# Keys transposed by DMA from the second pass on, and the state updates of a pass grouped on two column halves

**Trace summary.** One profiled execution on the slowest core, in us unless ns is written; L12 is line 12 of the kernel. 1 busy time (PEld: TensorE's weight loads), 2 busy tenths in 40 slices (PEclk: granted clock), 3 DMA queues, 4 the chain that ended last, 5 costly groups with the idle time before them and its releaser, 6 DMA issues.

```text
span 317.7 us, 6115 instructions; the slowest of 8 cores (315.5 to 317.7 us)
## 1 busy us (share of the span) xinstructions
PE 295.1 (93%) x1890; PEld 150.0 (47%) x1890; DVE 226.9 (71%) x371; ACT 189.7 (60%) x414; POOL 97.2 (31%) x103
## 2 busy tenths in 40 slices
PE   0499999999998999999999899999999999999991
PEld 0374445554463455654443354555444445554451
DVE  3558746896669849897968583889963845787664
ACT  2637536754595678667417957787408856564245
POOL 1994001131580021243027232242105040332053
PEclk9999999999999999999999999999999999999998
DMA  6999999998234014258784942741553111000625
GB/s 158 202 171 158 166 163 168 231 177 231 85 131 135 0 43 160 61 142 186 188 163 125 306 124 84 198 127 45 140 117 134 66 66 68 2 1 19 221 82 228
DMA packets 28879, 41.87 MB, mean 132 GB/s; under 512 B 10088, under 2 KB 18928, under 8 KB 28464
## 3 DMA queue, kind: packets, MB, share of 16 engines
q1 hardware_dynamic: 23808, 29.37, 30.9%
q0 software_dynamic: 4752, 11.77, 21.6%
q10 hardware_dynamic: 288, 0.35, 0.4%
HBM read 38.10 MB, written 10.95 MB: 154 GB/s over the span
## 4 chain that ended last, share of the span: by engine, by line
PE 87%; DMA 7%; DVE 2%; issue 2%; POOLq 1%; ACT 0%; another core or an unknown queue 0%; POOL 0%; DVEq 0%; ACTq 0%; SPq 0%
PE ps L652 49%; PE ps L662 17%; PE ps L822 8%; DMA X<-x_all 4%; DMA w_in_bf<-w_in_l 3%; PE ps L1009 2%; PE ps L648 2%; PE ps L882 1%; PE ps L845 1%; PE ps L889 1%; PE ps L878 1%; PE ps L837 1%; PE ps L628 1%; PE ps L747 1%; PE ps L1164 1%
## 5 line engine op out<-in xcount | busy, mean ns | idle before, releaser
L652 PE MATMUL ps<-hT,w_in_bf 128*128 128x512 bf16 x752 | 172.0, 379 | 1.6 <-ACT f L767 1.0
L652 PEld LDWEIGHTS ps<-hT,w_in_bf 128*128 128x128 bf16 x752 | 71.5, 98 | 83.2 <-issue 4.9
L682 POOL TENSOR_TENSOR X<-X,fg_sb 128x1024 f32<-128x1024 f32 x14 | 34.2, 2449 | 79.8 <-ACT xs L587 67.5
L587 ACT ACTIVATE xs<-X 128x1024 bf16<-128x1024 f32 x31 | 32.6, 1051 | 30.9 <-DVE X L671 23.3
L639 ACT ACTIVATE f<-ps 128x512 f32<-128x512 f32 (+1 forms) x34 | 19.6, 581 | 31.9 <-PE ps L652 25.4
L671 DVE TENSOR_TENSOR X<-ps,X 128x512 f32<-128x512 f32 x28 | 18.6, 686 | 24.1 <-PE ps L662 18.8
L662 PE MATMUL ps<-w_out_bf,mixC 128*128 128x512 bf16 (+1 forms) x136 | 34.8, 366 | 0.0
L662 PE MATMUL ps<-w_out_bf,mixG 128*128 128x512 bf16 (+1 forms) x136 | 33.2, 366 | 0.6 <-DMA w_out_bf<-w_out_l 0.6
L822 PE MATMUL ps<-w_v_bf,hT 128*128 128x512 bf16 x128 | 29.4, 379 | 0.6 <-DVE ATm L841 0.6
L640 ACT ACTIVATE f<-f 128x512 f32<-128x512 f32 (+1 forms) x34 | 20.9, 617 | 1.7
L641 ACT ACTIVATE f<-f 128x512 f32<-128x512 f32 (+1 forms) x34 | 20.9, 614 | 1.2
(11 more groups left out here) (177 smaller groups left out, 444.8 us busy)
## 6 DMA issues: line engine op xcount, KB each, us to landing
X<-x_all SPq DMA_DIRECT2D x23, 512.0 KB, 4.9
y<-X SPq DMA_DIRECT2D x14, 512.0 KB, 2.8
w_in_bf<-w_in_l POOLq DMA_DIRECT2D x24, 256.0 KB, 21.2
X<-x_all POOLq DMA_DIRECT2D x4, 512.0 KB, 25.6
w_out_bf<-w_out_l POOLq DMA_DIRECT2D x2, 1024.0 KB, 48.8
X<-gla_in SPq DMA_DIRECT2D x8, 256.0 KB, 4.6
gla_s<-X SPq DMA_DIRECT2D x8, 256.0 KB, 3.7
w_v_bf<-w_v_l POOLq DMA_DIRECT2D x1, 1024.0 KB, 23.2
```

The lines of the kernel that those rows point to most:

```text
L587: op("act", lambda e: e.activation(out=junk.t[:], in_=src.t[:], func=AF.Square, accum_out=st.t[:, 0:1]), 1.15, [src.r], [junk.r, st.r], ke ...
L652: op("pe", lambda e: [e.matmul(out=bank.t[:], lhsT=w_in_bf[:, c, kc, :], rhs=hT.t[:, kc, :], start=(kc == 0), stop=(kc == KC - 1)) for kc ...
L682: op("pool", lambda e: e.tensor_tensor(out=xb.t[:], in0=xb.t[:], in1=fgb.t[:], op=ALU.mult), 2.4, [xb.r, fgb.r], [xb.r], key + 2, fill)
```

**Starting point.**

| what | value |
|---|---|
| median of the runs | 322.3 us (lowest 321.22) |
| profiled execution: its time, its span | 319.36 us, 317.7 us |
| TensorE busy (matmuls) | 295.1 us, 93% of the span |
| VectorE busy | 226.9 us, 71% |
| ScalarE busy | 189.7 us, 60% |
| GpSimd busy | 97.2 us, 31% |
| granted TensorE clock, the 8 cores | 0.993 to 0.997 |

**Task.**

```python
    def step(S, inp):
        qc, kc, vc, gc = inp                         # (B,H,C,DK|DV)
        b = jnp.cumsum(gc, axis=2)                   # cumulative log decay within chunk
        inter = jnp.einsum('bhtk,bhkv->bhtv', qc * jnp.exp(b), S)
        ...
        A = jnp.einsum('bhtk,bhtsk,bhsk->bhts', qc, decay, kc)
        intra = jnp.einsum('bhts,bhsv->bhtv', A, vc)
        b_last = b[:, :, -1:, :]
        S_new = jnp.exp(b_last[:, :, 0, :])[..., None] * S + jnp.einsum(
            'bhsk,bhsv->bhkv', kc * jnp.exp(b_last - b), vc)
        return S_new, inter + intra
```

**Modification.** The key tile `kz` loses its zero columns. In the first pass TensorE still transposes the keys, with one copy out instead of two; from the second pass on two DMA transposes on SyncE's queue write each half of `kz` from `kt`. The state updates of all four chunks are issued as two groups of eight matmuls ahead of the chunk loop: each head has 64 columns of the array and writes its 64 partitions of the result, two chunks share one bank. The running state and its bf16 copy are made for all four chunks ahead of the loop (`Sbf` has six buffers instead of two), and each chunk's output takes the copy kept for it. The memset of `kz` is gone.

```diff
--- before.py
+++ after.py
@@ -461,7 +461,7 @@
         LR = pool("lr", 1, [128, 512], BF16)
         QP = pool("qp", 2, [128, 4, 2, 128], BF16)
         KT = pool("kT", 2, [128, 512], BF16)
-        KZ = pool("kz", 1, [128, 4, 2, 2, 128], BF16)
+        KZ = pool("kz", 1, [128, 4, 2, 128], BF16)
         VT = pool("vt", 6, [128, 512], BF16)
         SG = pool("sg", 2, [128, 4, 512], BF16)
         MC = pool("mixC", 5, [128, 512], BF16)
@@ -472,7 +472,7 @@
         AM = pool("ATm", 2, [128, 4, 128], BF16)
         SF = pool("S", 2, [128, 2, 128], F32)
         SM = pool("Sm", 2, [128, 2, 128], F32)
-        SBF = pool("Sbf", 2, [128, 2, 128], BF16)
+        SBF = pool("Sbf", 6, [128, 2, 128], BF16)
         SQ = pool("sq", 2, [128, 512], BF16)
         PS = _Pool([_Slot(es.enter_context(nc.psum_tensor("ps%d" % i, [128, 512], F32)), "ps%d" % i)
                     for i in range(8)], True)
@@ -546,8 +546,6 @@
                 QP.inits.append(op("dve", lambda e, s=s: e.memset(s.t[:], 0.0), 0.91, [], [_Res()], 1, soft=s.soft))
             op("dve", lambda e: e.memset(rms.t[:], 1.0), 0.17, [], [rms.r], 20)
             op("dve", lambda e: e.memset(rms.t[:, 0:128:LS], 0.0), 0.1, [], [rms.r], 20)
-            for s in KZ.slots:
-                KZ.inits.append(op("dve", lambda e, s=s: e.memset(s.t[:], 0.0), 1.76, [], [_Res()], 6, soft=17.0))
             for b in (qps, kTs, vts):
                 op("dve", lambda e, b=b: e.memset(b.t[:], 0.0), 0.45, [], [b.r], 25)
 
@@ -804,18 +802,20 @@
                         out=qp[p].t[rows, :, hh, :], in0=bank.t[rows, :].rearrange("p (c n) -> p c n", c=4),
                         in1=ebq[p].t[rows, :].rearrange("p (c n) -> p c n", c=4), op=ALU.mult), 0.7,
                        [bank.r, ebq[p].r], [qp[p].r], p0 + 10 + 2 * p)
-            kz = KZ.new()
-            tr = PS.new()
-
-            def trv():
-                return tr.t[:].bitcast(BF16).rearrange("p (c q n) -> p c q n", c=4, q=2)
-            op("pe", lambda e: [e.transpose(out=trv()[:, c, p, :], in_=kt[p].t[:, c * 128:(c + 1) * 128], identity=ident)
-                                for c in range(4) for p in range(2)], 0.61, [kt[0].r, kt[1].r, R_id], [tr.r], p0 + 12)
-            for hh in range(2):
-                cols = slice(hh * 64, (hh + 1) * 64)
-                any_op({"act": (lambda e, hh=hh, cols=cols: e.copy(out=kz.t[:, :, :, hh, cols], in_=trv()[:, :, :, cols]), 0.59),
-                        "dve": (lambda e, hh=hh, cols=cols: e.tensor_copy(out=kz.t[:, :, :, hh, cols], in_=trv()[:, :, :, cols]), 0.45)},
-                       [tr.r], [kz.r], p0 + 12)
+            kz = KZ.new(2)
+            if i < 1:
+                tr = PS.new()
+
+                def trv():
+                    return tr.t[:].bitcast(BF16).rearrange("p (c q n) -> p c q n", c=4, q=2)
+                op("pe", lambda e: [e.transpose(out=trv()[:, c, p, :], in_=kt[p].t[:, c * 128:(c + 1) * 128], identity=ident)
+                                    for c in range(4) for p in range(2)], 0.61, [kt[0].r, kt[1].r, R_id], [tr.r], p0 + 12)
+                any_op({"act": (lambda e: e.copy(out=kz.t[:], in_=trv()), 1.0),
+                        "dve": (lambda e: e.tensor_copy(out=kz.t[:], in_=trv()), 0.8)}, [tr.r], kz.R, p0 + 12)
+            else:
+                for p in range(2):
+                    dma("sp", lambda e, p=p: e.dma_start(out=kz.t[:, :, p, :], in_=kt[p].t[:], transpose=True), _Tslot(kz, p),
+                        [kt[p].r], [kz.R[p]], p0 + 8, 512 * KB)
             vts_ = []
             for t in range(4):
                 bank = PS.new()
@@ -828,6 +828,40 @@
             g_step(2, p0 + 22)
             g_step(3, p0 + 24)
 
+            sus = [PS.new(), PS.new()]
+            for s2 in range(2):
+                op("pe", lambda e, s2=s2: [e.matmul(out=sus[s2].t[hh * 64:(hh + 1) * 64, b * 256 + p * 128:b * 256 + (p + 1) * 128],
+                                                    lhsT=kz.t[:, 2 * s2 + b, p, hh * 64:(hh + 1) * 64],
+                                                    rhs=vts_[2 * s2 + b].t[:, (2 * p + hh) * 128:(2 * p + hh + 1) * 128],
+                                                    start=True, stop=True, skip_group_check=True) for b in range(2) for p in range(2) for hh in range(2)],
+                   0.163 + 0.225 + 0.095, kz.R + [vts_[2 * s2].r, vts_[2 * s2 + 1].r], [sus[s2].r], p0 + 23)
+            befores = []
+            for c in range(4):
+                su, so = sus[c // 2], (c % 2) * 256
+                S0, S0b = state["S"], state["Sb"]
+                befores.append(S0b)
+                S1, S1b = SF.new(), SBF.new()
+                elb = lambda c=c: el.t[:, :, c:c + 1].broadcast_to([128, 2, 128])
+                if S0 is None:
+                    op("dve", lambda e, su=su, so=so, S1=S1, elb=elb: e.tensor_tensor(
+                        out=S1.t[:], in0=su.t[:, so:so + 256].rearrange("p (a n) -> p a n", a=2), in1=elb(), op=ALU.mult), 0.45,
+                       [su.r, el.r], [S1.r], p0 + 24 + c)
+                else:
+                    tm = SM.new()
+                    op("dve", lambda e, su=su, so=so, tm=tm, S0=S0: e.tensor_tensor(
+                        out=tm.t[:], in0=su.t[:, so:so + 256].rearrange("p (a n) -> p a n", a=2), in1=S0.t[:], op=ALU.add), 0.45,
+                       [su.r, S0.r], [tm.r], p0 + 24 + c)
+                    mul = lambda e, tm=tm, S1=S1, elb=elb: e.tensor_tensor(out=S1.t[:], in0=tm.t[:], in1=elb(), op=ALU.mult)
+                    any_op({"pool": (mul, 0.75), "dve": (mul, 0.45)}, [tm.r, el.r], [S1.r], p0 + 24 + c)
+                if not (last and c == 3):
+                    any_op({"act": (lambda e, S1=S1, S1b=S1b: e.copy(out=S1b.t[:], in_=S1.t[:]), 0.42),
+                            "dve": (lambda e, S1=S1, S1b=S1b: e.tensor_copy(out=S1b.t[:], in_=S1.t[:]), 0.3)},
+                           [S1.r], [S1b.r], p0 + 24 + c)
+                else:
+                    dma("sp", lambda e, S1=S1: [e.dma_start(out=gla_p_d.rearrange("(pr hh) k v -> hh k pr v", hh=2)[hh],
+                                                            in_=S1.t[hh * 64:(hh + 1) * 64, :, :]) for hh in range(2)],
+                        _Late(S1), [S1.r], [], p0 + 60, 128 * KB, n=2, out=True, cost=0.8)
+                state["S"], state["Sb"] = S1, S1b
             mg = []
             for c in range(4):
                 kc_ = p0 + 24 + 9 * c
@@ -841,34 +875,7 @@
                 op("dve", lambda e, at=at, am=am: e.tensor_tensor(out=am.t[:], in0=at.t[:].rearrange("p (h n) -> p h n", h=4),
                                                                   in1=maskP.unsqueeze(1).broadcast_to([128, 4, 128]), op=ALU.mult), 0.7,
                    [at.r, R_cb], [am.r], kc_)
-                su = PS.new()
-                op("pe", lambda e, su=su, c=c, v=v: [e.matmul(out=su.t[:, p * 128:(p + 1) * 128], lhsT=kz.t[:, c, p, hh, :],
-                                                              rhs=v.t[:, (2 * p + hh) * 128:(2 * p + hh + 1) * 128],
-                                                              start=(hh == 0), stop=(hh == 1)) for p in range(2) for hh in range(2)],
-                   0.39, [kz.r, v.r], [su.r], kc_ + 1)
-                S0, S0b = state["S"], state["Sb"]
-                S1, S1b = SF.new(), SBF.new()
-                elb = lambda c=c: el.t[:, :, c:c + 1].broadcast_to([128, 2, 128])
-                if S0 is None:
-                    op("dve", lambda e, su=su, S1=S1, elb=elb: e.tensor_tensor(
-                        out=S1.t[:], in0=su.t[:, 0:256].rearrange("p (a n) -> p a n", a=2), in1=elb(), op=ALU.mult), 0.45,
-                       [su.r, el.r], [S1.r], kc_ + 1)
-                else:
-                    tm = SM.new()
-                    op("dve", lambda e, su=su, tm=tm, S0=S0: e.tensor_tensor(
-                        out=tm.t[:], in0=su.t[:, 0:256].rearrange("p (a n) -> p a n", a=2), in1=S0.t[:], op=ALU.add), 0.45,
-                       [su.r, S0.r], [tm.r], kc_ + 1)
-                    mul = lambda e, tm=tm, S1=S1, elb=elb: e.tensor_tensor(out=S1.t[:], in0=tm.t[:], in1=elb(), op=ALU.mult)
-                    any_op({"pool": (mul, 0.75), "dve": (mul, 0.45)}, [tm.r, el.r], [S1.r], kc_ + 1)
-                if not (last and c == 3):
-                    any_op({"act": (lambda e, S1=S1, S1b=S1b: e.copy(out=S1b.t[:], in_=S1.t[:]), 0.42),
-                            "dve": (lambda e, S1=S1, S1b=S1b: e.tensor_copy(out=S1b.t[:], in_=S1.t[:]), 0.3)},
-                           [S1.r], [S1b.r], kc_ + 1)
-                else:
-                    dma("sp", lambda e, S1=S1: [e.dma_start(out=gla_p_d.rearrange("(pr hh) k v -> hh k pr v", hh=2)[hh],
-                                                            in_=S1.t[hh * 64:(hh + 1) * 64, :, :]) for hh in range(2)],
-                        _Late(S1), [S1.r], [], kc_ + 10, 128 * KB, n=2, out=True, cost=0.8)
-                state["S"], state["Sb"] = S1, S1b
+                S0b = befores[c]
```

**Forecast.** The prediction took TensorE as the bound: 1.35 us of key transposes plus 1.3 to 1.8 us of state updates, together 2.6 to 3.1 us off 322.3 us, less 0.3 us for the new order, gave 319.8 us, range 317.3 to 323.0.

**Outcome.** New time over old: 0.993, so faster.

The kernel after takes 318.37 us (median of 15 runs, 317.56 to 319.55), the kernel before 320.69 us over the 15 runs that are to be compared with them (322.3 us was the median of the first three). The ratio is 0.993, 95% interval 0.9908 to 0.9951: faster by 0.7%, or 2.3 us.

A forecast was written before the change was run, and what follows sets the result against it.

The forecast's parts named there:

- a gain of 2.8 us less 0.3: Whole kernel: transposes and state updates together save 2.6 to 3.1 us; 0.3 us is taken off for the new order.
- within 2%, slightly faster: Whole kernel: a time within 2% of the kernel before got chance 0.88; the point forecast was 319.8 us from 322.3.
- TensorE bounds the kernel, so its work comes off the time: Chain of waits: 87% of the span is TensorE work, back to back in the third pass, so savings there shorten the time.
- The key transposes of three passes are worth 1.35 us: Last three passes: key transposes leave TensorE, eight at 0.45 us per pass, 1.35 us in all.
- Column halves take 1.3 to 1.8 us off the state updates: State updates, 3.5 us over sixteen chunks: neighbouring matmuls on column halves run side by side, saving 1.3 to 1.8 us.
- the ratio of the decode's updates: Decode updates, 512 columns on column halves: four took 0.55 us against 0.86 us for full ones, 36% less.
- The DMA transposes are covered by TensorE's work, and their queue is no danger: Between keys and state updates: 10.4 us of projections cover the six new transposes (3.7 us median at twice the size) and queue delay.
- The queue's danger: Input-load queue: late transposes stall TensorE some 3 us in each of three passes, about 329 us; slower by over 2%: 0.07.
- The new order gives or takes about a microsecond, here 0.3 us lost: All engines: the scheduler's new order can give or take about a microsecond; 0.3 us is taken off the gain.

**Why the prediction held in its number and missed in two of its steps.**

The prediction was 319.8 us with a range of 317.3 to 323.0, from 322.3 us and a gain of 2.8 us less 0.3. Measured were 318.37 us and a gain of 2.3 us against 320.69 us. The forecast (within 2%, slightly faster) held. That the number came out so near is in part luck. The gain is a difference of two larger numbers of which the prediction knew only part: TensorE finished 4.8 us sooner, and the tail behind it, from the start of its last group of matmuls to the end, grew from 7.5 to 10.5 us.

- *TensorE bounds the kernel, so its work comes off the time.* Right for the work: with only the work of the key transposes put back and the order kept, the kernel took 319.96 us, 1.6 us more than 318.37. But of the 4.8 us by which TensorE was done sooner, only 1.8 us came off the spans.
- *The key transposes of three passes are worth 1.35 us.* Right: in the same run the last matmuls came 1.4 us later.
- *Column halves take 1.3 to 1.8 us off the state updates.* This step failed: the saving was 0.7 us. It took the ratio of the decode's updates, four matmuls of 512 columns, as a percentage, where part of it is a fixed price for each group. By the spacing in the traces a group of sixteen such matmuls with its edges costs 0.66 us, one of eight 0.44 and one of four 0.33, where four with zero columns cost 0.22. From these three numbers a matmul on a column half costs an estimated 0.0275 us, half of the 0.055 us of a full one, and each group 0.22 us on top, at its two edges. So inside a group the pairing is the ideal one, and a group gains only beyond eight matmuls. That was so in three of the four passes. Put alone into the kernel before, in groups of four, column halves made it slower: 321.99 us, ratio 1.0069 (1.0036 to 1.0102). The Trainium skill, "TensorEngine Tiling (Array Packing)", Key Properties, says that changing the tiling mode, not merely the tile, drains TensorE. The fixed price of 0.22 us a group in these traces agrees.
- *The DMA transposes are covered by TensorE's work, and their queue is no danger.* Right for the transposes: they landed after a median of 3.5 us (at most 4.6), and TensorE waited for none. The queue's danger came from elsewhere, at the end of the kernel (next step).
- *The new order gives or takes about a microsecond, here 0.3 us lost.* This step failed, by its size in both directions. TensorE waited 2.8 us less for others in the new order (2.5 us in place of 5.3), 1.0 us of it at the gates of the third pass. The decode's updates, which lie in seven groups in place of five, took by the price above an estimated 0.4 us of that back. And the tail became 3.0 us longer. The input loads of the last pass are released by fixed times of the plan, and TensorE was further on at those times. The load of the second output tile also stood in its queue behind a small store of the convolution state, which waited 5.6 us for ScalarE, and VectorE added that tile behind the third. With the loads of the first two tiles released 8 us earlier in the plan the kernel after took 316.02 us (four runs, ratio 0.9836 to the kernel before, 0.9777 to 0.9895; tail 7.6 us). The same edit in the kernel before gave 320.39 us, ratio 0.9983 (0.9945 to 1.0022), nothing.

The main cause of the 0.7% is thus: TensorE, the bound, does about 1.8 us less work (1.35 us of transposes and 0.7 us of grouped updates, less what the decode's updates took more) and waits 2.8 us less in the new order, and late input loads at the end give 3.0 us of it back. The work of the transposes and the late loads are shown by runs of their own; whether the release time or the store did more to the loads was not tried apart. With the updates back in the chunks, where that load went out ahead of the store, it was still late by 2.2 to 2.5 us and the tail was 9.2 us. The 0.7 us are read from the trace. The waits hang on the order as a whole. With the transposes back on TensorE the kernel took 321.04 us (ratio 1.0007, 0.9974 to 1.0039), with the updates back in the chunks on column halves 322.07 us (1.0065, 1.0025 to 1.0104). In both the waits were back at 5.3 and 5.6 us, the gate wait of 1.0 to 2.1 us among them. So the grouping without the DMA transposes brought nothing, and the DMA transposes with small groups of column halves were a loss. The DMA transposes alone, with zero columns kept, were not tried. Which detail of the order removes the waits was not tried apart either, so the cause of this part stays open.

**What to carry to other kernels.**

When the engine that bounds a kernel is made quicker, look at every transfer whose release is a fixed time or a fixed place in the old order: its slack shrinks by what was gained, and in the tail it shows at once. Look also at what stands ahead of it in its queue: a small store that waits for its data holds up every load behind it. Column halves for matmuls of 128 columns paid here only in groups of more than eight; count the edges of each group, and take the price from a group of the same length and column count. If a number came out as forecast, compare still where the bounding engine ends and how long the tail is, for two errors can meet in one sum.

**What the runs showed of the hardware.**

After a short stand of TensorE the granted clock fell on some cores and not on others. With the key transposes back on TensorE (321.04 us), every core had the same two waits of 0.9 and 1.2 us at the gates of the third pass. The timeline of core 0 and then of core 3 shows the matmuls that follow:

```profile
171.58 5.34 PE L650 MATMUL ps<-hT,w_in_bf 128*128 128x512 bf16 x24 [1.21 <-ACT f L765]
```

```profile
172.18 7.03 PE L650 MATMUL ps<-hT,w_in_bf 128*128 128x512 bf16 x24 [1.21 <-ACT f L765]
```

The same 24 matmuls took 1.7 us more on core 3. The granted clock from 172 to 180 us was 0.79 there and on cores 5 and 6, 0.84 on core 7, and 1.00 on cores 0, 1, 2 and 4; of the levels 2.4 and 1.2 GHz the first four were thus on the lower one for part of that stretch. Cores 3, 5 and 6 had spans of 318.0 to 318.4 us, core 7 316.9 and core 0 316.3. Why the same waits lowered the clock on four cores only stays open.
